# A two-layer hybrid backbone on one core: values in column halves, pairwise norm sums, two feed-forward chunks side by side, latent tokens first, last expert reordered

## The diff under test

- Attention's product with the values: before, the probabilities were the stationary operand and 64 value columns moved. After, the values are stationary, and the two heads of a pair write the two halves of the output partitions. The result has the channels on the partitions; ScalarE copies it, TensorE transposes it once per pair, and VectorE scales it by the reciprocal denominators. The sink exponentials and the denominators are made for two units at a time. The norms that follow in the same loop come two steps later (`SHIFT`).
- Norm sums of the three norms after the first: VectorE adds pairs of squares, TensorE multiplies each block of 128 tokens of a pair sum with one column of ones, so that the sum stands one token per partition; the root and the reciprocal are taken on 128 x 4 (or 128 x 2) elements, put on a diagonal, and spread over the partitions by a matmul into PSUM, from where the normed state reads them.
- Feed-forward of layer 0: the first two chunks behind the norm are multiplied in one loop, the second three steps behind the first; the second's split is made ahead of the norm.
- Layer 1's first norm makes the units of the latent tokens first; the chunk that needs the context is the fourth and not the third. Its sums stand within the modulation rows. The splits of two chunks are made between the units.
- The last expert: the two `spot` masks are made earlier, and the splits of the last two down chunks stand ahead of other work.

```diff
+        def in_col(layer, j):
+            return ((6, 7, 8, 0, 2, 4, 1, 3, 5), (6, 7, 0, 8, 2, 4, 1, 3, 5))[layer][j]
...
+        KV_AT = (2, 3)
...
+        LAG = 3
+
+        def gemm_pair(pe, n0, w, ready):
+
+            for k in range(KT + LAG):
+                for c in range(2):
+                    kk = k - (LAG if c else 0)
+                    if not 0 <= kk < KT:
+                        continue
+                    s = (n0 + c) % 2
+                    if kk == 0:
+                        pe.wait_ge(sem("lo_done"), n0 + c + 1)
+                    if c == 0:
+                        pe.wait_ge(*ready(kk))
+                    for mt in range(2):
+                        a = kk * CW + mt * P
+                        last = product(pe, (wh[:, s, a:a + P], wl[:, s, a:a + P]), (xh[:, kk, 0:w], xl[:, kk, 0:w]),
+                                       ps[:, 2 * s + mt, 0:w], kk == 0, kk == KT - 1)
+                    if kk == KT - 1:
+                        last.then_inc(sem("gemm_done"), 1)
...
+            if (layer, norm) == (1, 0):
+                return lambda k: (sem("xl"), 4 * KT + k + 1)
...
+                if k == 3:
+                    spread()
...
+                if v == 1:
+                    for p in range(KT // 2):
+                        norm_pe(pe, (1, 0), p)
+                if v == 2:
+                    pe.wait_ge(sem("h_ffn"), 2 * KT)
+                    norm_spread(pe, (1, 0))
...
+        def norm_add(dve, key, p):
...
+            dve.wait_ge(sem("sq"), KT * q + 2 * p + 2)
...
+            dve.tensor_tensor(pair_sum(key, p), square_of(key, 2 * p), square_of(key, 2 * p + 1), ALU.add).then_inc(
+                sem("sq_used"), 1)
+
...
 
         def root_act(act, key):
...
+        def z_first(act):
+            n0, col = first_chunk[1, "in"], in_col(1, 0)
+            act.wait_ge(sem("gemm_done"), n0 + 1)
+            b = 2 * (n0 % 2)
+            act.activation(z[:, 2 * col:2 * col + 2, 0:SEQ], ps[:, b:b + 2, 0:SEQ], ACT.Copy).then_inc(sem("z1"), 1)
...
+            if key == (1, 0):
...
                 k, s = norm_unit(key, u)
+                if key == (1, 0) and u == KT + 2:
+                    n = first_chunk[1, "in"]
+                    z_first(act)
+                    split_hi(act, n + 2)
                 act.wait_ge(sem("tn"), 2 * KT * q + u + 1)
                 act.activation(x2[:, k, :] if key == (1, 1) else xh[:, k, span(s)], tmp4[:, u % 4, :], ACT.Identity,
                                bias=modc(key[0], s, 3 * key[1] + SH1, k)).then_inc(sem("xh"), 1)
 
-        def norm_pe(pe, key, k0=0, k1=KT):
+        def norm_pe(pe, key, p):
             q, w = 2 * key[0] + key[1], norm_w[key]
-            for k in range(k0, k1):
-                pe.wait_ge(sem("sq"), KT * q + k + 1)
-                pe.matmul(ps[:, norm_bank(key), 0:w], ones, tmp[:, k % 2, 0:w], start=k == 0,
...
+                last = pe.matmul(ps[:, norm_bank(key), b:b + 1], pair_sum(key, p)[:, b * P:(b + 1) * P], ones[:, 0:1],
+                                 start=p == 0 and b == 0, stop=p == KT // 2 - 1 and b == w // P - 1,
+                                 skip_group_check=True)
+            last.then_inc(sem("sq_sum"), 1)
+
+        def norm_spread(pe, key):
+            q, w = 2 * key[0] + key[1], norm_w[key]
...
+                                 stop=True)
+            last.then_inc(sem("spread"), 1)
 
         def root_dve(dve, key):
             q, w = 2 * key[0] + key[1], norm_w[key]
             dve.wait_ge(sem("std"), q + 1)
-            dve.reciprocal(rstd[:, 0, 0:w], std[:, 0, 0:w]).then_inc(sem("rstd"), 1)
...
+            dve.reciprocal(std[:, 0, 8:8 + nb], std[:, 0, 0:nb]).then_inc(sem("rstd"), 1)
+            dve.wait_ge(sem("rstd"), rstd_count(q) + 1)
+            for b in range(nb):
+                dve.tensor_scalar(rstd[:, 0, b * P:(b + 1) * P], ident, std[:, 0, 8 + b:9 + b], None, ALU.mult).then_inc(
+                    sem("rstd"), 1)
 
         def norm_dve(dve, key):
             q, w = 2 * key[0] + key[1], norm_w[key]
             layer, norm = key
             if key != (0, 0):
                 root_dve(dve, key)
...
+                if key == (1, 0) and u == KT + 4:
+                    split_lo(dve, first_chunk[1, "in"] + 2)
                 if u < units:
                     k, s = norm_unit(key, u)
                     if u >= 4:
...
                 if u >= 2 and key != (1, 1):
                     k, s = norm_unit(key, u - 2)
...
+                        pe.wait_ge(pt_sem(layer, r), p + 1)
+                    if p == 0:
                         pe.wait_ge(sem("vtok"), layer + 1)
-                    if v >= 2 and v % 2 == 0:
-                        pe.wait_ge(sem("o"), NU * layer + v)
+                    if p >= 1:
+                        pe.wait_ge(sem("ot"), NU // 2 * layer + p)
                     for i in range(k1 - k0):
-                        last = pe.matmul(ps[:, 4, (v % 2) * HD:(v % 2 + 1) * HD], pt[:, v % 2, i * P:(i + 1) * P],
-                                         vtok[:, k0 + i, g * HD:(g + 1) * HD], start=i == 0, stop=i == k1 - k0 - 1)
+                        for r in range(2):
+                            last = pe.matmul(ps[r * HD:(r + 1) * HD, 4, 0:P],
+                                             vtok[:, k0 + i, g * HD:(g + 1) * HD], pt[:, r, i * P:(i + 1) * P],
+                                             start=i == 0, stop=i == k1 - k0 - 1)
                     last.then_inc(sem("o_ps"), 1)
+                p = u // 2 - 3
+                if u % 2 == 0 and 0 <= p < len(us) // 2:
+                    pe.wait_ge(sem("ot"), NU // 2 * layer + p + 1)
+                    if p >= 1:
+                        pe.wait_ge(sem("o"), NU * layer + 2 * p)
+                    elif layer:
+                        pe.wait_ge(sem("mod_out"), 5)
+                    pe.transpose(ps[:, 6, 0:P], turned[:, p % 2, :], ident).then_inc(
+                        sem("o_turn"), 1)
                 if u == 2 and layer:
                     mod_cols(pe, 4)
-                own_norms_pe(pe, layer, u - 2)
+                own_norms_pe(pe, layer, u - SHIFT)
 
         def att_act(act, layer):
...
-                if 4 <= u < len(us) + 4:
-                    v = u - 4
-                    hd, b = us[v]
-                    act.wait_ge(sem("o_ps"), NU * layer + v // 2 * 2 + 2)
-                    act.wait_ge(sem("rden"), NU * layer + v + 1)
-                    act.activation(otok[:, b, hd * HD:(hd + 1) * HD], ps[:, 4, (v % 2) * HD:(v % 2 + 1) * HD], ACT.Copy,
-                                   scale=rden[:, v:v + 1]).then_inc(sem("o"), 1)
-                own_norms_act(act, layer, u - 2)
+                p = (u - 5) // 2
+                if u % 2 and 0 <= p < len(us) // 2:
+                    act.wait_ge(sem("o_ps"), NU // 2 * layer + p + 1)
+                    if p >= 2:
+                        act.wait_ge(sem("o_turn"), NU // 2 * layer + p - 1)
+                    act.activation(turned[:, p % 2, :], ps[:, 4, 0:P], ACT.Copy).then_inc(
+                        sem("ot"), 1)
+                own_norms_act(act, layer, u - SHIFT)
 
         def att_dve(dve, layer):
...
+                    dve.wait_ge(sem("o_turn"), NU // 2 * layer + p + 1)
+                    dve.wait_ge(sem("rden"), NU // 2 * layer + p + 1)
+                    for v in (2 * p, 2 * p + 1):
+                        hd, b = us[v]
+                        c = v % 2 * HD
+                        dve.tensor_scalar(otok[:, b, hd * HD:(hd + 1) * HD], ps[:, 6, c:c + HD], rden[:, v:v + 1], None,
+                                          ALU.mult).then_inc(sem("o"), 1)
...
-        AFTER = 9
+        SHIFT = 4
+        AFTER = 7 + SHIFT
...
         def final_act(act, q):
             g = EXPERTS * (q + 1)
+            m_hi(act, q, EXPERTS - 1, EXPERTS - 1, MCH + 2)
             ye_act(act, q, EXPERTS - 2, gemms(q, EXPERTS, -(MCH - KT) - 1))
-            m_hi(act, q, EXPERTS - 1, EXPERTS - 1, MCH + 2)
+            m_hi(act, q, EXPERTS - 1, EXPERTS - 1, MCH + 3)
...
+                if kind == EXPERTS - 1 and j == KT:
+                    spot_dve(dve, EXPERTS - 2, spot)
+                    dve.wait_ge(sem("xg_ps"), gathers(q, EXPERTS // 2))
+                    spot_dve(dve, EXPERTS - 1, spot7)
...
-            spot_dve(dve, last - 1, spot)
-            dve.wait_ge(sem("xg_ps"), gathers(q, EXPERTS // 2))
-            spot_dve(dve, last, spot7)
-            ye_dve(dve, q, last - 1, gemms(q, EXPERTS, -(MCH - KT) - 1))
-            m_lo(dve, q, last, last, MCH + 2)
+            ye_dve(dve, q, last - 1, gemms(q, EXPERTS, -(MCH - KT) - 1),
+                   lambda: m_lo(dve, q, last, last, MCH + 2))
             m_lo(dve, q, last, last, MCH + 3)
...
+                        if layer and j == KV_AT[1]:
+                            pe.wait_ge(sem("xl"), 6 * KT)
+                        gemm_chunk(pe, n + j, 0, TOK if j == KV_AT[layer] else w)
...
-                        norm_pe(pe, (layer, 1), 2 * j - 2, 2 * j)
```

(119 more changed lines are left out.)

64 lines of the change are left out of this document (36 added, 28 removed).

## The computation

```
for layer in range(2):
    xn  = modulate(rmsnorm(h,  norm1_g), sh1, sc1)       # latent tokens
    xnc = modulate(rmsnorm(hc, norm1_g), ...)            # context tokens
    bg, cg, hu, q, k, v = split(xn @ w_in)               # 1024 x 2304
    # layer 1 needs of the context only its k and v
    y_conv = bg * conv3(cg * hu)
    y_attn = softmax(q k' * scale, +-128 window, all context keys, one sink per head) @ v   # 8 heads of 64, 2 kv heads
    h  = h + g1 * (concat(rmsnorm(y_conv), rmsnorm(y_attn)) @ w_out)
    xn2 = modulate(rmsnorm(h, norm2_g), sh2, sc2)
    h  = h + g2 * (swiglu(xn2) if layer == 0 else moe_top2_of_8(xn2))   # d_ff 2816; 8 experts of 1408
    # the context goes the same way in layer 0
```

## Baseline

| | before |
|---|---|
| time, median of three | 1275.26 us (1275.17 to 1278.08) |
| profiled execution: time, span | 1274.71 us, 1272.7 us |
| TensorE matmul busy | 1196.6 us, 94% of the span |
| VectorE busy | 813.4 us, 64% |
| ScalarE busy | 595.2 us, 47% |
| granted TensorE clock, mean | 0.98 of full speed |
| chain of waits that ended last | PE 85%, DVE 8%, ACT 3%, DMA 1%, issue 1% |

### One profiled run, no edit

One profiled execution on the slowest core, in us unless ns is written; L12 is line 12 of the kernel. 1 busy time (PEld: TensorE's weight loads), 2 busy tenths in 40 slices (PEclk: granted clock), 3 DMA queues, 4 the chain that ended last, 5 costly groups with the idle time before them and its releaser, 6 DMA issues.

```text
span 1272.7 us, 15450 instructions
## 1 busy us (share of the span) xinstructions
PE 1196.6 (94%) x5968; PEld 965.0 (76%) x5968; DVE 813.4 (64%) x930; ACT 595.2 (47%) x675; POOL 32.0 (3%) x64
## 2 busy tenths in 40 slices
PE   4899999899999999999997988889999999999996
PEld 2576766675888888888874877878888888888884
DVE  2737376727455544232236677568888989889896
ACT  3433248615122211222225447557766776777761
POOL 0000000100110000000000000000000000000000
PEclk8999999899999999999999999889999999999999
DMA  9764610282656462233232340439989989989980
GB/s 371 281 229 144 231 34 1 93 304 67 226 170 209 168 215 90 80 96 99 99 99 66 101 133 2 169 138 350 342 330 337 368 315 339 381 304 347 367 306 36
DMA packets 95686, 255.70 MB, mean 201 GB/s; under 512 B 6350, under 2 KB 55686, under 8 KB 91526
## 3 DMA queue, kind: packets, MB, share of 16 engines
q1 hardware_dynamic: 86224, 212.77, 46.7%
q0 software_dynamic: 8064, 41.95, 8.6%
q10 hardware_dynamic: 1334, 0.13, 0.1%
HBM read 253.77 MB, written 1.05 MB: 200 GB/s over the span
## 4 chain that ended last, share of the span: by engine, by line
PE 85%; DVE 8%; ACT 3%; DMA 1%; issue 1%; ACTq 0%; DVEq 0%
PE ps L308 24%; PE ps L309 24%; PE ps L310 24%; PE ps L766 3%; PE ps L734 2%; PE ps L1211 1%; PE ps L751 1%; DMA router<-in_moe_router_dram 1%; PE ps L580 1%; PE ps L419 1%; DVE tmp L601 1%; DVE wl L281 1%; DVE xl L606 1%; DVE mwl L1195 1%; PE ps L1249 1%
## 5 line engine op out<-in xcount | busy, mean ns | idle before, releaser
L1195 DVE TENSOR_TENSOR mwl<-mraw,mwh 128x2816 fp32r<-128x2816 f32 (+1 forms) x96 | 294.5, 3087 | 33.1 <-ACT mwh L1188 33.0
L308 PE MATMUL ps<-xh,wh 128*128 128x512 f32 (+1 forms) x768 | 287.5, 374 | 18.9 <-DVE xl L606 7.6
L309 PE MATMUL ps<-xl,wh 128*128 128x512 f32 (+1 forms) x768 | 281.7, 367 | 0.0
L310 PE MATMUL ps<-xh,wl 128*128 128x512 f32 (+1 forms) x768 | 281.4, 366 | 0.0
L1188 ACT ACTIVATE mwh<-mraw 128x2816 fp32r<-128x2816 f32 (+1 forms) x96 | 245.9, 2561 | 72.7 <-PE ps L310 71.7
L281 DVE TENSOR_TENSOR wl<-raw,wh 128x2048 fp32r<-128x2048 f32 x59 | 135.1, 2290 | 186.5 <-ACT wh L275 186.3
L308 PEld LDWEIGHTS ps<-xh,wh 128*128 128x128 f32 x768 | 147.4, 192 | 55.9 <-issue 16.1
L275 ACT ACTIVATE wh<-raw 128x2048 fp32r<-128x2048 f32 x59 | 112.6, 1908 | 115.6 <-PE ps L310 91.3
L309 PEld LDWEIGHTS ps<-xl,wh 128*128 128x128 f32 x768 | 147.5, 192 | 22.9 <-issue 0.7
L310 PEld LDWEIGHTS ps<-xh,wl 128*128 128x128 f32 x768 | 147.4, 192 | 23.1
L308 PE MATMUL ps<-mwh,xg_h 128*128 128x512 f32 (+1 forms) x384 | 144.9, 377 | 1.6 <-DVE hg L1438 1.6
(11 more groups left out here) (233 smaller groups left out, 1421.2 us busy)
## 6 DMA issues: line engine op xcount, KB each, us to landing
mraw<-in_moe_w_dram SPq DMA_DIRECT2D x128, 704.0 KB, 6.5
raw<-in_ffn_w_dram SPq DMA_DIRECT2D x33, 1024.0 KB, 5.3
mraw<-in_moe_w_dram SPq DMA_DIRECT2D x24, 1024.0 KB, 6.3
mraw<-in_moe_w_dram SPq DMA_DIRECT2D x40, 512.0 KB, 7.5
strip_w<-in_w_ada_dram POOLq DMA_DIRECT2D x19, 1024.0 KB, 6.8
raw<-in_w_in_dram SPq DMA_DIRECT2D x18, 1024.0 KB, 5.4
ada<-in_w_ada_dram POOLq DMA_DIRECT2D x32, 512.0 KB, 5.3
raw<-in_w_out_dram SPq DMA_DIRECT2D x8, 1024.0 KB, 6.0
```

Of the source, the lines that this page charges most:

```text
L308: pe.matmul(out_ap, lh, rh, start=first, stop=False)
L309: pe.matmul(out_ap, lh, rl, start=False, stop=False)
L310: return pe.matmul(out_ap, ll, rh, start=False, stop=last)
L1195: dve.tensor_tensor(mwl[:, m_slot(c), 0:n], mraw[:, m_slot(c), 0:n], mwh[:, c % 3, 0:n], ALU.subtract).then_inc(sem("mlo"), 1)
```

## Timing with the edit

The kernel needs nearly the same time, 0.38% less.

The changed kernel takes 1272.45 us (median of 14 runs, 1269.46 to 1274.78), the kernel before 1276.42 us beside it (14 runs, 1275.16 to 1281.23). The ratio is 0.9962 with a 95% interval of 0.9951 to 0.9974: 0.4% faster, where 1.3% was forecast. The profiled execution took 1271.02 us.

What follows compares the result with a forecast made beforehand. TensorE, busy for 94% of the span, was taken as the bound. Attention 3.5, norm sums 5, side by side chunks 1, layer 1 5 and last expert 2 sum to 16.5 us saved: 1259 us, range 1249 to 1268.

Steps and rivals of the forecast that it cites:

- the norm sums: Norms after the first: half as many sums, in narrow pieces, save about 7 us; the spreads return 2; 5 in the sum.
- Side by side chunks: Layer 0's first two feed-forward chunks: fill waits of about 2 us, but early and late splits leave 1 us net.
- Attention: Product with the values: halves side by side save about 20 us, transposes return 6; of 14 us, 3 to 4 count.
- the discount: Attention: only 3 to 4 of 14 us counted, as VectorE is nearly full in layer 0 and later norms keep TensorE waiting.
- Layer 1's start: Layer 1's first norm and input projection: latent tokens alone halve what the first chunk waits for; 5 us.
- Last expert: Masks of 0.79 us and the gating leave the chain ahead of the splits; 2 us.
- The strongest way to be wrong: Behind both attentions: later norms idle TensorE, its clock drops, VectorE limits the pairs; gives back 20 us, ending at 1279 us.

## Review

### Why the prediction was wrong

**Main cause.** The change won 12.3 us in attention (5.1), in layer 1's start (4.2) and in the last expert (3.0), and lost 6.9 us of it again in the stretches with the second norms (4.7 and 2.2): there the sums of squares, meant to be cheaper for TensorE, came to stand behind a longer chain on the other engines, and TensorE stood idle and lost its clock. With the wide sums put back in these two norms alone, and all else as changed, the kernel takes 1260.3 us and not 1272.45. The pairwise sums there cost 12.1 us where they were counted as a gain. That this kernel lies near the forecast of 1259 us is luck and no support for the forecast: it lacks the 5 us that the sums were to bring, and attention, layer 1's input projection, the last expert and the chunks side by side each bring more in the traces than was counted for them.

**The step that failed: the norm sums, counted at 5 us net.** The prediction took the number and width of the matmuls (15.3 us of wide sums against half as many narrow ones) and priced them as TensorE work. That price was about right: the sums of the three norms fell from 19.5 to 12.5 us of busy time, the 7 us expected, the spreads took 3.1 us and not 2, and at full clock a narrow sum of a pair took 0.95 us in four blocks, and the two wide ones that it replaces 1.88 us.

What it did not ask is what a sum waits for. Before, the squares came from ScalarE and went straight to TensorE. After, VectorE has to add them, and in its program the add stands behind the low part of the next weight chunk. The weights of the last output chunk land only at 272.0 us (at 272.6 us in the kernel before: eight loads of 1 MB for the modulation are issued just around theirs); high part, low part and add follow, and TensorE idles for 5.05 us ahead of a sum of 1.86 us, where it had waited 1.53 us. Behind the last chunk it idles for 4.27 us, where it had waited 0.69 us.

With squares and adds moved ahead of the splits in layer 0 the kernel took 1267.6 us, so 4.8 us of the 12.1 us are order by the medians (2.9 us by the traces). With this order TensorE still waited 3.6 us for the weights of the last chunk, and the 48 matmuls of that chunk then took 13.7 us. With the wide sums put back it spent 3.5 us between the same two chunks, 2.0 us of them on a sum, and the 48 matmuls took 11.2 us at a clock of 1.00: here the wide sum fills the wait for the weights. No run takes the rest of the 12.1 us apart: it holds the add as one more step behind the squares, the spread, the clock, and all of layer 1's loss.

VectorE works in the order of its program: the split runs from 274.04 us for 2.29 us, and the add starts at 276.25 us. By the Trainium skill, page "TensorE: Matmul & The Clock Gate", section "Architectural detail: the array is 16× 32×32, not 1× 128×128", the queues of ScalarE and VectorE are strictly first in, first out; the traces agree.

**What the sum left out: the clock.** After the first wait the granted clock was 0.70 for 7.6 us, after the second 0.55 for 6.5 us. The same 48 matmuls of the last output chunk took 12.49 us instead of 11.17, the first 24 records of the modulation strips 4.73 us, where all 32 of that group took 3.64 us before, and the narrow sums 1.86 us instead of 0.95: at the lower clock the narrow sum costs as much as the two wide ones. So in layer 0 the narrow sums saved 2.1 us of TensorE's busy time (5.6 against 7.7 us), and against it stand 7.0 us more idle time, 1.3 us in the last chunk, about 2.0 us in the strips and 1.1 us for the spread: 9.3 us net, where the traces of the changed kernel and of the one with the wide sums put back are 9.0 us apart in this stretch. The same shape cost 2.5 us in layer 1, where the last sum waits 1.84 us and the spread 0.87 us more and the clock is 0.74 behind them. The Trainium skill, page "TensorE: Matmul & The Clock Gate", section "What's actually happening", says that the slow clock is the default and that activity lifts it, with 1.2 and 2.4 GHz as the levels; that fits these stretches, where the clock is low only behind idle time.

**The third narrow norm lost too.** Layer 1's first norm was changed in the same way. From the last down projection to the first product of the input projection the kernel before took 14.5 us, with 7.6 us of wide sums and no wait of TensorE, at full clock. The changed one took 17.5 us: 4.8 us of narrow sums, waits of 1.35 and 1.12 us, a clock of 0.50 for 5.4 us behind them, and 1.3 us for the spread. These 3.0 us stand in the traces alone; no run put this norm's wide sums back.

**The shorter reciprocal bought nothing in layer 0's second norm.** The reciprocal fell from 3.35 us on 128 x 512 elements to 0.18 us on 128 x 4. But TensorE had 7 us of modulation strips to do meanwhile and starts the feed-forward only behind them, so this time was not on the path. The spread, which made the short reciprocal possible, was.

**Side by side chunks, counted at 1 us: right in sign, too small where they can work.** With the wide sums back, the stretch with these chunks took 78.0 us against 82.3 us before, 4.3 us less. Up to the first of these chunks the two traces take the same time (55.4 and 55.2 us); the two chunks take 22.7 us and not 27.1. With the narrow sums in place they were worth 0.7 us in the trace, and the kernel without them took 1272.1 us, no different from 1272.45: the wait was moved ahead of them.

**Attention, counted at 3 to 4 us: right.** The column halves took the product from 42.3 to 23.4 us, close to the 20 us expected. With attention put back the kernel took 1276.2 us, 3.7 us more. In the traces the two attention stretches are 5.1 us shorter than before. The reasons for the discount held in the main: 24 transposes cost 8.2 us of busy time (6 were counted), and VectorE is busy for 30.5 of the first 33 us. The page "TensorEngine Tiling (Array Packing)", section "When to Use Tiling", of the Trainium skill gives two-fold column tiling for a stationary operand of 64 columns; the measured 42.3 to 23.4 us is 1.8.

**Layer 1's start, counted at 5 us: right in sign, too small.** The stretch is 4.2 us shorter in the trace, but this is net of the 3.0 us that its norm lost: from the first product of the input projection on it is 7.1 us shorter. The idle time in the 15 us behind the norm fell from 3.9 to 0.7 us. **Last expert, counted at 2 us: 3.0 us.** TensorE's waits there fell from 6.5 us (4.0 for weight splits, 2.0 for a mask, 0.5 for a placement) to 3.4 us. These two rest on the traces alone and weren't tried by themselves.

**The strongest way to be wrong was named in the wrong place.** It had TensorE idle and its clock fall behind the attentions. The mechanism came true, but at the norms, mainly by the adds.

### What to carry to other kernels

Before a matmul is replaced by a cheaper one with a helper on another engine, ask what stands ahead of the helper in that engine's program and what that waits for; a helper behind a weight split inherits the arrival of the weights. Work that TensorE does while it would otherwise wait costs nothing: in layer 1's first norm 7.6 us of wide sums ran without a wait, and 4.8 us of narrow ones came with 2.5 us of waits. An idle gap costs a second time where the clock falls behind it. When a bundle of changes moves little, compare the time between the same matmuls stretch by stretch: gains of 12 us and losses of 7 look like a change of 0.4% in the total.

### What the runs showed of the hardware that was not expected

A wait of 4.27 us was followed by 6.5 us at a mean clock of 0.55, one of 5.05 us by 7.6 us at 0.70, one of 2.9 us (adds ahead of the splits) by 6.2 us at 0.58, while waits of 1.49 and 0.86 us in the same places left it at 1.00. The length of a wait alone does not tell: in layer 1's first norm waits of only 1.35 and 1.12 us, 4.8 us apart with narrow sums for 3.0 us of the time between, were followed by 5.4 us at 0.50. A matmul of one moving column is not nearly free: four blocks of a pair sum, eight records, took 0.95 us at full clock, half of what two sums over 512 columns took.
